# A hybrid encoder layer on eight cores: the division of the attention's values moves from VectorE to ScalarE

### Which function is being tuned?

```python
def sink_softmax(s, sinks):
    snk = jnp.broadcast_to(sinks.astype(jnp.float32).reshape(SWA_KV_HEADS, SWA_REP, 1, 1), s.shape[:-1] + (1,))
    p = jax.nn.softmax(jnp.concatenate([s, snk], axis=-1), axis=-1)
    return p[..., :-1]

def swa_prompt(q, k, v, sinks):
...
    s = jnp.einsum('bcqgrd,bckgd->bcgrqk', qc, kb).astype(jnp.float32) * (SWA_HD ** -0.5)
    s = jnp.where(valid[None, :, None, None, None, :], s, NEG_INF)
    p = sink_softmax(s, sinks)
    o = jnp.einsum('bcgrqk,bckgd->bcqgrd', p.astype(v.dtype), vb)
    return o.reshape(b, L, SWA_W)
```

### Which lines change?

The multiplication by the reciprocal leaves `values_normalise`, which becomes `denominators`. A new function of ScalarE, `values_scale`, does it in eight operations of 128 x 64, each with one column of `rden` as its scale, between the first and the second exponentials of the step. The semaphore `v_pvn` becomes `a_pvn`, and VectorE's reciprocal now waits for the division of the tile before. Also on ScalarE, the rounding of x (`x_cast`) goes behind the second exponentials, and the gate's tanh ahead of the scaling of the retention's v. For the last two tiles the division stands between the ReLUs of the MLP's first two units.

```diff
...
@@ -484,7 +484,7 @@
                 if s == NS - 1:
                     pe.wait_ge(v_gn, s)
                 elif s >= 1:
-                    pe.wait_ge(v_pvn, s)
+                    pe.wait_ge(a_pvn, s)
                 if s == 0:
                     pe.wait_ge(a_Sb, 2)
                     pe.wait_ge(g_qtm, 2)
@@ -590,7 +590,7 @@
                     pe.wait_ge(d_ms[p], n_ms(s))
                 for hf in range(2):
                     if s < NS - 3 and hf == 0:
-                        pe.wait_ge(v_pvn, s + 2)
+                        pe.wait_ge(a_pvn, s + 2)
                     elif s < NS - 3:
                         pe.wait_ge(v_S, n_kv(s + 2))
                     elif s == NS - 3 and hf == 0:
@@ -647,7 +647,7 @@
                 transposes(B_SWA[cc], P[cc], 128, 6)
 
             def o_last(s):
-                pe.wait_ge(v_pvn, s + 1)
+                pe.wait_ge(a_pvn, s + 1)
                 pe.wait_ge(v_tr, TR["P0"] if s == NS - 2 else TR["mix"])
                 transposes(B_SWA[0] if s == NS - 2 else B_SWA[1], o_sb, 128, 4)
@@ -831,6 +831,21 @@
                                              AF.Exp, bias=nm[s % 2][:, o:o + 1], scale=0.125)
                 ins.then_inc(a_ex, 1)
 
+            def values_scale(s):
+                n = 1 if s == 0 else 4
+                act.wait_ge(v_rden, s + 1)
+                if s == 1:
+                    act.wait_ge(d_os, 16)
+                elif s == NS - 1:
+                    act.wait_ge(p_tr, TR["o15"])
+                elif s >= 2:
+                    act.wait_ge(d_ms[(s - 1) % 3], n_ms(s - 1))
+                for f in range(n):
+                    for g in range(2):
+                        ins = act.activation(o_sb[:, f * 128 + g * 64:f * 128 + g * 64 + 64], PB[B_PV[g]][:, f * 65:f * 65 + 64],
+                                             AF.Copy, scale=rden[:, g, f:f + 1])
+                ins.then_inc(a_pvn, 1)
+
             def x_cast(s):
                 if s == 0:
                     act.wait_ge(v_xz, 1)
@@ -943,26 +958,29 @@
                     sq_copy(s + 1)
                     skv_copies(s + 1)
                 exps(s, 0)
+                if s >= 1 and nxt:
+                    values_scale(s - 1)
                 if s >= 3:
                     ln_normalise(s - 3)
+                if s >= 1:
+                    exps(s, 1)
                 if s + 2 < NS:
                     x_cast(s + 2)
-                if s >= 1:
-                    exps(s, 1)
+                if nxt:
+                    gate_tanh(s + 1)
                 if s == 1:
                     scale_w_out(range(0, 2))
                 if nxt:
                     v_decay(s + 1)
                 if s == 1:
                     scale_w_out(range(2, 4))
-                if nxt:
-                    gate_tanh(s + 1)
                 sink_exp(s)
                 if 4 <= s < 11:
                     x1_cast(X1_ORDER[s - 4])
             for fc in range(8):
                 relu(0, fc)
                 if fc == 3:
+                    values_scale(NS - 2)
                     ln_normalise(NS - 3)
             x1_cast(BLK[2][0])
             for u in range(1, NU):
@@ -970,6 +988,8 @@
                     relu(u, fc)
                     if 2 <= u <= 3 and fc < len(BLK[u + 1]):
                         x1_cast(BLK[u + 1][fc])
+                    if u == 1 and fc == 3:
+                        values_scale(NS - 1)
                     if u == 1 and fc == 7:
                         x1_cast(BLK[2][1])
                         ln_normalise(NS - 2)
@@ -1078,7 +1098,7 @@
                     dve.scalar_tensor_tensor(nm[s % 2][:, cc * 4:cc * 4 + 4], mx, -0.125, nsink[:, cc * 4:cc * 4 + 4],
                                              op0=ALU.mult, op1=ALU.min).then_inc(v_nm, 1)
 
-            def values_normalise(s):
+            def denominators(s):
                 p = s % 2
                 dve.wait_ge(p_pv, s + 1)
                 dve.wait_ge(a_sexp, s + 1)
@@ -1095,18 +1115,9 @@
                                  sexp[p][:, :].rearrange("p (c g f) -> p g f c", c=2, g=2)[:, g], op=ALU.add)
                 ins.then_inc(v_den, 1)
                 dve.wait_ge(v_den, s + 1)
+                if s >= 1:
+                    dve.wait_ge(a_pvn, s)
                 dve.reciprocal(rden[:, :, 0:n], den[:, :, 0:n]).then_inc(v_rden, 1)
-                dve.wait_ge(v_rden, s + 1)
-                if s == 1:
-                    dve.wait_ge(d_os, 16)
-                elif s == NS - 1:
-                    dve.wait_ge(p_tr, TR["o15"])
-                elif s >= 2:
-                    dve.wait_ge(d_ms[(s - 1) % 3], n_ms(s - 1))
-                for g in range(2):
-                    ins = TT(o_sb[:, 0:128 * n].rearrange("p (f g d) -> p f g d", g=2, d=64)[:, :, g, :], slots(g)[:, :, 0:64],
-                             rden[:, g, 0:n].unsqueeze(2).broadcast_to([128, n, 64]), op=ALU.mult)
-                ins.then_inc(v_pvn, 1)
 
             def qk_copy():
                 dve.wait_ge(p_tr, TR["qk"])
@@ -1339,7 +1350,7 @@
                 if s == NS - 1:
                     residual(NS - 4)
                 if s >= 1 and nxt:
-                    values_normalise(s - 1)
+                    denominators(s - 1)
                 if nxt:
                     rope_sk(s + 1)
                 if nxt:
@@ -1361,12 +1372,12 @@
                     qk_last_copy()
                 elif s >= 2:
                     residual(s - 2)
-            values_normalise(NS - 2)
+            denominators(NS - 2)
             P_copy(0)
             P_copy(1)
             o_copy(NS - 2)
             mix_copy()
-            values_normalise(NS - 1)
+            denominators(NS - 1)
             o_copy(NS - 1)
             residual(NS - 2)
             residual(NS - 1)
@@ -1710,7 +1721,7 @@
 
             def o_transposes(s):
                 i = s % 3
-                sp.wait_ge(v_pvn, s + 1)
+                sp.wait_ge(a_pvn, s + 1)
                 if s == 0:
                     sp.dma_start_transpose(out=osT.unsqueeze(1), in_=o_sb[:, 0:128]).then_inc(d_os, 16)
                     return
```

More of the change, by code:

```diff
@@ L346, in build_nc @@
             "p_proj", "p_sc", "p_o", "p_kv", "p_ss", "p_pv", "p_op", "p_up", "p_dn", "p_tr"))
-        (a_gcol, a_wo, a_sq, a_V, a_kvf, a_v, a_th, a_Sb, a_ex, a_sexp, a_lnn, a_xb, a_x1bf, a_hr, a_n2, a_lnb, a_lnw, a_sd) = (sem(n) for n in (
+        (a_gcol, a_wo, a_sq, a_V, a_kvf, a_v, a_th, a_Sb, a_ex, a_sexp, a_lnn, a_xb, a_x1bf, a_hr, a_n2, a_lnb, a_lnw, a_sd, a_pvn) = (sem(n) for n in (
             "a_gcol", "a_wo", "a_sq", "a_V", "a_kvf", "a_v", "a_th", "a_Sb", "a_ex", "a_sexp", "a_lnn", "a_xb", "a_x1bf",
-            "a_hr", "a_n2", "a_lnb", "a_lnw", "a_sd"))
-        (v_rq, v_rk, v_sr, v_sq, v_sk, v_skf, v_mx, v_nm, v_den, v_rden, v_pvn, v_tr, v_mask, v_S, v_gst, v_gmv, v_gate, v_gn, v_oadd,
+            "a_hr", "a_n2", "a_lnb", "a_lnw", "a_sd", "a_pvn"))
+        (v_rq, v_rk, v_sr, v_sq, v_sk, v_skf, v_mx, v_nm, v_den, v_rden, v_tr, v_mask, v_S, v_gst, v_gmv, v_gate, v_gn, v_oadd,
          v_lst, v_lmv, v_lst2, v_st2, v_rs, v_nmr, v_w2, v_yadd, v_y) = (sem(n) for n in (
-             "v_rq", "v_rk", "v_sr", "v_sq", "v_sk", "v_skf", "v_mx", "v_nm", "v_den", "v_rden", "v_pvn", "v_tr", "v_mask", "v_S", "v_gst",
+             "v_rq", "v_rk", "v_sr", "v_sq", "v_sk", "v_skf", "v_mx", "v_nm", "v_den", "v_rden", "v_tr", "v_mask", "v_S", "v_gst",
              "v_gmv", "v_gate", "v_gn", "v_oadd", "v_lst", "v_lmv", "v_lst2", "v_st2", "v_rs", "v_nmr", "v_w2", "v_yadd", "v_y"))
```

### What did one profiled run look like?

How to read it: one execution, slowest core, us unless ns; L and a number is a source line. 1 busy time by engine, 2 the same in 40 slices (tenths; PEclk the granted TensorE clock), 3 DMA queues, 4 the chain that set the end, 5 groups by cost and what they waited for, 6 DMA issues and landing times.

```text
span 820.8 us, 14418 instructions; the slowest of 8 cores (809.0 to 820.8 us)
## 1 busy us (share of the span) xinstructions
PE 737.3 (90%) x4329; PEld 364.9 (44%) x4329; DVE 400.0 (49%) x1006; ACT 275.2 (34%) x612; POOL 425.9 (52%) x485
## 2 busy tenths in 40 slices
PE   1459789989999997799989999999999999999993
PEld 0124345445544453454435555454555455544441
DVE  0116778978999997433211123122232121266777
ACT  0114645646565554334211211211111222153342
POOL 8012457667767777753834344332333433356675
PEclk9879999999999998999999999999999999999997
DMA  9999585586678649804295055400065300011113
GB/s 144 158 233 155 105 192 123 124 191 131 156 150 183 141 98 148 168 1 80 31 172 104 1 66 71 69 2 1 1 78 77 52 1 1 1 52 59 78 78 154
DMA packets 127483, 78.56 MB, mean 96 GB/s; under 512 B 86928, under 2 KB 115760, under 8 KB 127408
## 3 DMA queue, kind: packets, MB, share of 16 engines
q1 hardware_dynamic: 97552, 51.78, 28.3%
q0 software_dynamic: 29856, 25.86, 22.4%
HBM read 71.50 MB, written 9.47 MB: 99 GB/s over the span
## 4 chain that ended last, share of the span: by engine, by line
PE 66%; DMA 10%; DVE 7%; issue 6%; SPq 5%; POOL 3%; ACT 2%; DVEq 1%; ACTq 0%; POOLq 0%
PE pb L684 24%; PE pb L715 23%; PE pb L431 10%; DMA WA<-w_in 6%; PE pb L612 5%; DMA swaT<-o_sb 2%; DVE yacc L1255 2%; SPq L1722 1%; DMA x1T<-x1bf 1%; DVE yacc L1289 1%; DVE ylst L1261 1%; SPq L1692 1%; DMA PTall<-Pall 1%; DVE pb L1070 1%; POOL WA L1394 1%
## 5 line engine op out<-in xcount | busy, mean ns | idle before, releaser
L1591 POOL TENSOR_TENSOR hT<-hr 128x384 bf16<-128x384 bf16 (+2 forms) x160 | 140.3, 880 | 229.7 <-ACT hr L909 229.1
L431 PE MATMUL pb<-WA,xT 128*128 128x512 bf16 (+3 forms) x816 | 189.8, 382 | 42.3 <-DMA WA<-w_in 37.5
L684 PE MATMUL pb<-x1T,WA 128*128 128x384 bf16 (+2 forms) x1120 | 204.8, 343 | 9.8 <-ACT hr L909 8.4
L909 ACT ACTIVATE hr<-pb 128x384 bf16<-128x384 f32 (+2 forms) x160 | 82.5, 517 | 295.3 <-PE pb L684 285.5
L1255 DVE TENSOR_TENSOR yacc<-yacc,pb 128x512 f32<-128x512 f32 x96 | 65.8, 685 | 198.7 <-PE pb L715 198.7
L684 PEld LDWEIGHTS pb<-x1T,WA 128*128 128x128 bf16 x1120 | 109.3, 99 | 103.0 <-issue 18.4
L431 PEld LDWEIGHTS pb<-WA,xT 128*128 128x128 bf16 (+1 forms) x816 | 79.7, 103 | 126.4 <-issue 62.7
L715 PE MATMUL pb<-WB,hT 128*128 128x512 bf16 x512 | 112.1, 379 | 0.1
L715 PE MATMUL pb<-WA,hT 128*128 128x512 bf16 x512 | 112.1, 379 | 0.0
L715 PEld LDWEIGHTS pb<-WB,hT 128*128 128x128 bf16 x512 | 50.0, 98 | 60.1 <-issue 0.6
L715 PEld LDWEIGHTS pb<-WA,hT 128*128 128x128 bf16 x512 | 50.1, 98 | 59.7
(11 more groups left out here) (153 smaller groups left out, 744.4 us busy)
## 6 DMA issues: line engine op xcount, KB each, us to landing
yacc<-xpt SPq DMA_DIRECT2D x16, 512.0 KB, 4.4
yacc<-xp SPq DMA_DIRECT2D x16, 512.0 KB, 5.1
y_p<-yacc SPq DMA_DIRECT2D x15, 512.0 KB, 2.7
WA<-w_up POOLq DMA_DIRECT2D x14, 512.0 KB, 8.8
WA<-w_in POOLq DMA_DIRECT2D x5, 1024.0 KB, 31.2
WA<-w_down POOLq DMA_DIRECT2D x8, 512.0 KB, 7.0
WB<-w_down POOLq DMA_DIRECT2D x8, 512.0 KB, 6.8
yacc<-w_out POOLq DMA_DIRECT2D x2, 1024.0 KB, 43.7
```

The lines of the kernel that those rows point to most:

```text
L431: ins = pe.matmul(PB[BANK[name]][0:R, 0:c1 - c0], lhsT=xT[s % 2][:, kc, 0:R], rhs=w_in_sb(name)[:, kc, :], start=(kc == 0), stop=(kc == 7))
L684: ins = pe.matmul(PB[up_bank(fc)][:, 0:ncol], lhsT=wup(bi, fc // 2)[:, kc, fc % 2 * 128:fc % 2 * 128 + 128], rhs=x1T[b][:, kc, :], start=( ...
L909: act.activation(hr[n % 2][:, 0:ncol], PB[up_bank(fc)][:, 0:ncol], AF.Relu).then_inc(a_hr, 1)
L1591: TT(hT[u % 2][:, fc, 0:ncol], hr[n % 2][:, 0:ncol], hr[n % 2][:, 0:ncol], op=ALU.mult).then_inc(g_hT, 1)
```

### How fast was the old version?

| | |
|---|---|
| time, median of 3 | 819.56 us (818.75 to 825.11) |
| the profiled execution | 822.34 us, span of its slowest core 820.8 us |
| TensorE busy | 737.3 us (90%) |
| VectorE busy | 400.0 us (49%) |
| ScalarE busy | 275.2 us (34%) |
| GpSimd busy | 425.9 us (52%) |
| spans of the cores | 809.0 to 820.8 us, granted clock 0.962 to 0.977 |

### Did it help?

New time over old: 1.0087, so slower.

The changed kernel took 826.65 us (median of 10, 822.49 to 830.17) against 820.34 us for the kernel before (817.28 to 827.77). The ratio is 1.0087, 95% interval 1.0063 to 1.0112: slower by 0.9%. The cores have spread apart: in the profiled execution their spans go from 810.0 to 828.4 us, where before they went from 809.0 to 820.8 us. The slowest core sets the time. In some executions of any of these kernels one die's clock stays low throughout; they are left out of the ratios, but not of the medians.

What follows compares the result with a forecast made beforehand. The prediction took TensorE to set the pace in the attention, with at most 0.5 us a step to gain. A third of that coming back, about 2 us in all, took 819.6 to 817.5 us, range 810 to 825.

Steps and rivals of the forecast that it cites:

- the slack: SyncE's queue: transposed probabilities land 2.5 us before the next product with the values wants them; shrinks to 0.6 us, holds.
- The operations: ScalarE's division of the values: eight operations of 64 columns, 0.24 us each, 1.9 us for eight.
- the lateness: Divided values, ready at 244.96 before, come behind the four exponentials and end near 246.9: 1.9 us later.
- The gain: Attention steps: a third of 0.5 us a step comes back through the earlier mask and gate, about 2 us.
- The bound: TensorE in the attention, busy 29.05 of 30 us: at most 0.5 us a step, 6.5 us over some thirteen.
- The other outcome that the prediction named: Transposes slower, probabilities last, TensorE waits 0.6 us in each of thirteen steps: 827.5 us; chance of over 1% slower 0.14.

### Why was the prediction wrong?

It said 817.5 us, a gain of 2 us, within 810 to 825 us. The kernel took 826.65 us against 820.34 us. The direction was wrong and the time lay outside the range.

**The main cause** is where the divided values stand in SyncE's one queue of transposes. The move to ScalarE makes them ready later. The queue is in order, so the transposes of the queries, the keys and the probabilities behind them start later too, and TensorE waits for the probabilities ahead of its product with the values. With the transposes of the values alone moved behind those of the probabilities, the changed kernel took 812.9 us instead of 826.65 us, every engine's arithmetic the same. With the division moved later still on ScalarE, the same swap of places took it from 828.12 to 812.68 us. In the kernel before, the swap was worth only 2 to 3 us (816.8 us from two executions).

**The step that failed is the slack.** The prediction had the transposed probabilities "landed at 254.29", 2.5 us ahead of the product that needs them, and let the move use 1.9 us of it. It took the end of the transpose's row in the queue (252.12 + 2.17) for its landing, which is when its semaphore reports it done. The trace of the kernel before has the landing as a view of its own, for the transposes on one line. This is the one at 252.12:

```profile
L1709 SPq DMA_TRANSPOSE PTall<-Pall x1: 2174/2174/2174, 252.1 to 252.1; - x1
...
DMA to landing us min/median/max: 4.0/4.0/4.0
```

It landed at 256.1 us, and the product that needs it started at 256.69 us. Where TensorE waits for a landing in that kernel, the product starts 0.6 us behind it, and no step has less. So the slack was nothing, not 2.5 us. Five of the twelve steps between 120 and 315 us on this core have the same 0.6 us: the transposes were already at the limit. In the changed kernel the transpose at 254.77 us landed after 3.3 us, and the next, at 273.6 us, after 4.9 us:

```profile
L1720 SPq DMA_TRANSPOSE PTall<-Pall x1: 1397/1397/1397, 273.6 to 273.6; - x1
...
who waited for it (us, times):
  PE pb L573: 2.4, 1
...
DMA to landing us min/median/max: 4.9/4.9/4.9
```

The queue's row is 1.40 us there and the landing 4.9 us; TensorE waited 2.4 us for it. For the one at 254.77 us the DMA view, cut from issue to landing into 40 slices of 0.08 us, shows when bytes move:

```profile
DMA  3000001000000017999999999999999830000289
```

They move from about 1.2 to 2.7 us behind the issue, and the landing follows about 0.6 us behind them. The Trainium skill, "DMA: Bandwidth & Descriptors", section "Anatomy of one DMA — SWDGE (gpsimd) path", puts about 2.0 us of fixed cost on a DMA issued by GpSimd, most of it the confirmation of the last write ahead of the semaphore. For this transpose of SyncE the part of the 3.3 us without its bytes is of like size, about 1.8 us, but two thirds of it lie ahead of the first byte.

**The operations were sized right, the lateness came out at half.** Eight operations of 64 columns were put at 1.9 us; they took 1.75 us, 0.22 us each. The values were to be ready 1.9 us later. In steps without a wait the transposes of the values start 5.3 us after the product on the slowest core; on the slowest core before, it was 3.6 to 4.7 us in nine of twelve steps, 4.4 us by the median. That is 0.9 us more, because the exponentials ahead of the division start earlier too: mostly 2.2 us after the product, where it was 2.7 to 3.0 us in most steps. Lateness alone doesn't make the loss. With the division left on VectorE and put behind its rotary products of q, the values were some 0.7 us later and the kernel took 821.14 us, as before (ratio 0.9999). Why the changed kernel, 0.2 us later still, has three of eight cores in a wait at every second step is not shown. The landing times at the end of this document go with it.

**The gain was sized too small.** The prediction had TensorE idle for 0.5 us a step at most, and a third of that, 0.17 us, to come back. With the transposes of the values moved back in the queue in both kernels, a step went from 15.9 us (division on VectorE) to 15.35 us (on ScalarE), 0.55 us less. The bound took TensorE's busy time in a step as fixed. Three steps of each of these two kernels, first with the division on VectorE and then on ScalarE, show that it is not:

```profile
204.00:251.62 47.62, 45.81 (x348) 23.10 (x344) 43.76 (x130) 27.86 (x72) 35.16 (x43) 1.00 0.67 160
```
```profile
246.79:292.52 45.73, 45.18 (x349) 23.26 (x347) 42.28 (x124) 30.77 (x94) 35.36 (x43) 1.00 0.59 144
```

Over the three steps TensorE's idle time fell from 1.81 to 0.55 us, and its busy time (the first figure behind the length) from 45.81 to 45.18 us. Besides, the bound was read from a window without a wait (29.05 of 30 us busy); from 160 to 190 us the same core was busy for 26.52 us, with a wait of 2.8 us for the probabilities in it.

**The other outcome that the prediction named had the right mechanism, and its time was near by luck.** It had the probabilities come last and TensorE wait 0.6 us for them in each of thirteen steps, for 827.5 us (the sum is 827.4). The waits on the slowest core were 13.7 us in six steps, 2.0 to 2.8 us each, with none between. It left out both the cost of the clock below and the gain above, which pull in opposite directions. It had been given a small chance because of the slack that was not there.

**A term that nobody had put in is the clock.** Windows of the slowest core of the changed kernel, around the wait that ended at 244.86 us; the column behind the busy times of the five engines is the granted clock:

```profile
242.00:244.00 2.00, 0.64 (x8) 0.20 (x5) 1.79 (x7) 1.22 (x6) 1.86 (x4) 1.00 1.07 69
244.00:246.00 2.00, 0.80 (x25) 0.74 (x27) 1.04 (x6) 0.94 (x4) 0.60 (x2) 0.84 1.06 158
246.00:248.00 2.00, 2.00 (x6) 0.72 (x5) 0.64 (x5) 2.00 (x11) 0.00 (x0) 0.50 1.14 140
248.00:250.00 2.00, 2.00 (x12) 0.94 (x11) 0.96 (x2) 1.22 (x2) 0.00 (x0) 0.80 0.81 268
250.00:252.00 2.00, 2.00 (x14) 0.76 (x12) 1.66 (x4) 0.00 (x0) 1.40 (x3) 1.00 1.02 340
```

After the wait the clock is at 0.50, which is 1.2 GHz, and comes back after 248 us. The same follows each of the six waits on this core. The projection behind the wait took 3.18 us, and the next one, at full clock, 1.89 us: each such wait costs about 1.3 us more than itself. The Trainium skill, "TensorE: Matmul & The Clock Gate", section "Part 1: The HAM clock gate (the "warmup" mystery)", lists 1.2 GHz and 2.4 GHz as the two states of the clock gate; the 0.50 and 1.00 of these rows agree with it. Over 130 to 310 us the clock was 0.95 on this core, and 0.99 on the slowest core before.

**Put together,** ten steps of the slowest core took 170.5 us after and 161.6 us before. After, they hold five waits, 11.6 us, and by estimate five times 1.3 us for the clock; before, one wait of 2.8 us and 1.3 us. That leaves 15.2 us a step after and 15.7 us before. So by this estimate the gain of 0.5 us a step, 5 us in ten steps, is in the changed kernel as well, and 14 us more of waits and low clock bury it.

### What carries over to other kernels?

Before work moves to an engine that is free, ask in which queue its result stands and what stands behind it. A late entry of an in-order queue delays all that follows, needed or not, and what room there is for it is read as the landing time of the last entry against the start of its consumer, never as the end of its row. Where the late result is not needed soon, put it last in the queue together with the move: here the division on ScalarE lost 0.9% without that and gained 0.8% with it. Of these 0.8% the queue order alone, with the division left on VectorE, gave 0.2 to 0.4% (two executions).

### What did the runs show of the hardware that was not expected?

The landing time of one and the same transpose has two clusters. On the slowest core of the changed kernel it was 3.3 to 3.9 and 4.8 to 5.0 us in turn, from 1.3 to 1.7 us in the queue. On core 7 it was 3.3 to 3.9 us in every step; there the waits for probabilities came to 2.7 us in all, and the core ended at 811.3 us. The traces say what goes with it. These are lines of the DMA view of the slowest core, from issue to landing, for the transpose at 254.77 us and for that at 273.59 us:

```profile
q14 instruction: 1, 0.01, 0.6%
...
PTall<-Pall SPq DMA_TRANSPOSE x1, 3.3
```
```profile
q8 instruction: 1, 0.02, 1.2%
q14 instruction: 1, 0.01, 0.8%
...
PTall<-Pall SPq DMA_TRANSPOSE x1, 4.9
```

In the slow case a transfer of the instruction queue q8 ran on the DMA engines at the same time. (Its 1.2% of sixteen engines over 4.95 us is 1.0 us of one engine.) Such a transfer fell 0.2 to 3.2 us behind the issue in exactly the six slow ones of the twelve on this core. Over all cores of all eight kernels, from 115 to 315 us, it did so for 125 of the 137 transposes of probabilities that took 4.6 us or more to land, and for 14 of the 469 that took less than 3.7 us. That this transfer holds up the last bytes of the transpose is an inference; no run changed it.

The slow landings do not make the loss alone. With the division moved later still, a core whose landings never took over 3.9 us ended at 828.1 us, 0.3 us from the slowest. Nor do they set the effect of the queue order: in the profiled executions every core's step was shorter with the new order (15.3 to 15.5 us against 16.0 to 17.1 us), and slow landings occurred there too.

The clock also fell where no long wait is recorded: core 7 of the changed kernel had 0.95 over 130 to 310 us with TensorE busy for 175.87 of the 180 us. From 250 to 252 us, for one, it was granted 0.81, which is neither 0.50 nor 1.00. What causes this was not tried.
